# Regrouping the output matmuls of a gated linear attention block: head by head instead of pairs of heads

### What is the reference?

```python
def step(state, inp):
    qi, ki, vi, gi = inp
    b = jnp.cumsum(gi, axis=-2)
    b_last = b[..., -1:, :]
    q_t = qi * jnp.exp(b)
    k_t = ki * jnp.exp(-b)
    att = jnp.where(mask, jnp.einsum('bhld,bhmd->bhlm', q_t, k_t), 0.0)
    o = jnp.einsum('bhld,bhde->bhle', q_t, state) + jnp.einsum('bhlm,bhme->bhle', att, vi)
    k_dec = ki * jnp.exp(b_last - b)
    state = state * jnp.exp(b_last)[..., 0, :, None] + jnp.einsum('bhld,bhle->bhde', k_dec, vi)
    return state, o
```

### Which lines change?

The output matmuls are issued head by head. Before, each pair of heads had the two full-row matmuls and then four state matmuls whose halves of the rows alternate (`r` is the inner loop). After, each head has its full-row matmul, and its two state matmuls follow in the same half of the rows. Operands, places in PSUM, the number of matmuls, the waits and the signal at the end stay as they are.

```diff
-                    for p in range(2):
-                        for r in range(2):
-                            h = 2 * p + r
-                            pe.matmul(PS[:, 2 + r, p * 128:p * 128 + 128], GVT[:, b, h * 128:h * 128 + 128],
-                                      ATT[:, n % 2, (2 * r + p) * 128:(2 * r + p) * 128 + 128], start=True, stop=False)
+                    for h in range(4):
+                        p, r = divmod(h, 2)
+                        o = PS[:, 2 + r, p * 128:p * 128 + 128]
+                        pe.matmul(o, GVT[:, b, h * 128:h * 128 + 128], ATT[:, n % 2, (2 * r + p) * 128:(2 * r + p) * 128 + 128], start=True, stop=False)
                         for k in range(2):
                             half = k if z == 0 else 1 - k
-                            for r in range(2):
-                                at = p * 128 + half * 64
-                                last = pe.matmul(PS[:, 2 + r, at:at + 64],
-                                                 ST[64 * r:64 * r + 64, (2 * n + k) % 6, p * 128:p * 128 + 128],
-                                                 QT[64 * r:64 * r + 64, p, b * 128 + half * 64:b * 128 + half * 64 + 64],
-                                                 start=False, stop=(k == 1))
+                            st = ST[64 * r:64 * r + 64, (2 * n + k) % 6, p * 128:p * 128 + 128]
+                            last = pe.matmul(o[:, half * 64:half * 64 + 64], st,
+                                             QT[64 * r:64 * r + 64, p, b * 128 + half * 64:b * 128 + half * 64 + 64],
+                                             start=False, stop=(k == 1))
                     last.then_inc(sem("gla_o"), 1)
```

### What does the profiler show before the change?

One profiled execution on the slowest core, in us unless ns is written; L12 is line 12 of the kernel. 1 busy time (PEld: TensorE's weight loads), 2 busy tenths in 40 slices (PEclk: granted clock), 3 DMA queues, 4 the chain that ended last, 5 costly groups with the idle time before them and its releaser, 6 DMA issues.

```text
span 2737.7 us, 33024 instructions
## 1 busy us (share of the span) xinstructions
PE 2512.5 (92%) x12668; PEld 1822.4 (67%) x12668; DVE 1093.5 (40%) x1820; ACT 936.5 (34%) x1538; POOL 341.1 (12%) x236
## 2 busy tenths in 40 slices
PE   6999789989988997899999999998989989999898
PEld 3888554346646885666577647887867754688786
DVE  3000333444221002564243625666444463466644
ACT  3121224444212114553322614333242362333323
POOL 0333000110004335000100000001430000100042
PEclk7999789999998999999999999999999999999999
DMA  6222141100012220112222022332322201233231
GB/s 254 62 63 66 56 170 62 39 16 1 24 39 63 67 64 16 62 47 99 69 85 77 2 63 89 94 92 85 93 77 85 77 1 41 83 95 97 85 92 47
DMA packets 51866, 191.53 MB, mean 70 GB/s; under 512 B 5755, under 2 KB 6139, under 8 KB 51484
## 3 DMA queue, kind: packets, MB, share of 16 engines
q1 hardware_dynamic: 51740, 189.77, 21.8%
HBM read 187.65 MB, written 2.10 MB: 69 GB/s over the span
## 4 chain that ended last, share of the span: by engine, by line
PE 84%; DVE 6%; ACT 6%; issue 2%; POOL 1%; DMA 1%; SPq 0%; DVEq 0%; ACTq 0%; POOLq 0%
PE PS L263 9%; PE PS L516 6%; PE PS L518 6%; PE PS L517 6%; PE PS L491 5%; PE PS L492 5%; PE PS L493 5%; PE PS L1342 5%; PE PS L1369 3%; PE PS L1922 3%; PE PS L1923 3%; PE PS L1924 3%; PE PS L1355 3%; PE PS L694 2%; PE PS L850 2%
## 5 line engine op out<-in xcount | busy, mean ns | idle before, releaser
L491 PE MATMUL PS<-HN_HI,W_HALF 128*128 128x512 f32 (+1 forms) x800 | 278.5, 348 | 25.9 <-POOL W_HALF L466 24.0
L516 PE MATMUL PS<-H_HI,W_SPLIT 128*128 128x512 f32 x704 | 280.5, 398 | 6.6 <-DVE W_SPLIT L2218 6.6
L518 PE MATMUL PS<-H_HI,W_SPLIT 128*128 128x512 f32 x704 | 278.7, 396 | 0.0
L493 PE MATMUL PS<-HN_HI,W_HALF 128*128 128x512 f32 (+1 forms) x800 | 278.6, 348 | 0.0
L492 PE MATMUL PS<-HN_LO,W_HALF 128*128 128x512 f32 (+1 forms) x800 | 278.5, 348 | 0.0
L517 PE MATMUL PS<-H_LO,W_SPLIT 128*128 128x512 f32 x704 | 278.4, 395 | 0.0
L263 PE MATMUL PS<-SB,WT 128*128 128x512 f32 (+1 forms) x640 | 250.1, 553 | 6.2 <-DVE SB L1492 4.1
L466 POOL TENSOR_TENSOR W_HALF<-WT,W_HALF 128x512 fp32r<-128x512 f32 x116 | 155.9, 1345 | 594.4 <-ACT W_HALF L452 594.4
L263 PEld LDWEIGHTS PS<-SB,WT 128*128 128x128 f32 x640 | 121.9, 191 | 132.5 <-issue 122.1
L405 ACT ACTIVATE W_SPLIT<-WT 128x1024 fp32r<-128x1024 f32 x88 | 93.0, 1059 | 299.6 <-PE PS L518 262.8
L544 DVE COPY SB<-PS 128x768 f32<-128x768 f32 (+2 forms) x29 | 25.6, 884 | 418.0 <-PE PS L493 418.0
(11 more groups left out here) (243 smaller groups left out, 4367.7 us busy)
## 6 DMA issues: line engine op xcount, KB each, us to landing
WT<-weights SPq DMA_DIRECT2D x329, 512.0 KB, 3.6
SB<-rpb SPq DMA_DIRECT2D x16, 512.0 KB, 4.1
XT<-tokens SPq DMA_DIRECT2D x4, 768.0 KB, 11.0
out<-HT SPq DMA_DIRECT2D x4, 512.0 KB, 2.6
SB<-late SPq DMA_DIRECT2D x1, 1280.0 KB, 6.1
SB<-con SPq DMA_DIRECT2D x1, 1184.0 KB
SB<-late SPq DMA_DIRECT2D x1, 512.0 KB, 8.4
SB<-vec SPq DMA_DIRECT2D x1, 237.5 KB, 2.9
```

Source lines behind the costliest of these rows:

```text
L491: pe.matmul(dst, hi, HN_HI[:, c, at:end], start=(c == 0), stop=False)
L493: last = pe.matmul(dst, lo, HN_HI[:, c, at:end], start=False, stop=(c == KC - 1))
L516: pe.matmul(PS[:, s, :], hi, H_HI[:, c, :], start=(c == 0), stop=False)
L518: last = pe.matmul(PS[:, s, :], lo, H_HI[:, c, :], start=False, stop=(c == KC - 1))
```

### What were the times without the change?

| | |
|---|---|
| time, median of 3 runs | 2739.5 us (2738.07 to 2740.35) |
| profiled execution, its own time | 2739.5 us |
| its span in the trace | 2737.7 us |
| TensorE matmul busy | 2512.5 us (92%) |
| VectorE, ScalarE, GpSimd busy | 40%, 34%, 12% |
| mean granted TensorE clock | 0.961 |
| chain that ended last | TensorE 84%, VectorE 6%, ScalarE 6%, waits on DMA 1% |

### What happened to the run time?

Slower: a run takes 1.4% more time than it did.

The kernel became slower: 2779.1 us against 2739.6 us of the kernel before in the same comparison, a ratio of 1.0144 (95% interval 1.0127 to 1.0163), or 39.6 us. The spans in the two traces differ by 2778.6 - 2737.7 = 40.9 us, and 40.5 us of that lie in TensorE's pieces of the scan. The mean granted clock is 0.952, against 0.961 before.

The account below looks back on a forecast made before the run. TensorE was taken to bound the scan; ten output blocks at the full clock (15.8 us) and two at the lower (5.7 us) sum to 21.5 us more. Put slightly under that sum, the forecast was 2759 us, range 2749 to 2766 us.

Parts of the forecast that it names:

- What sets the end: Scan: TensorE bounds it, output matmuls follow without a gap, 2.46 us a block, and nothing near has slack.
- The cost of a change between full-row and half-row matmuls: Output blocks: about 0.26 to 0.31 us behind a group's last start; eight changes instead of four, 4.04 us a block.
- cheaper case: Output blocks: state passes of one half follow at half the 0.11 us distance, making the sum about 12 us.
- Lost overlap or more changes: Output blocks: the change removes overlap of the row halves and doubles changes from four to eight, 1.58 us more a block.
- The rival of no change: Output blocks: next head's loads and passes enter the emptying half; 0.18 us more a block, about 2742 us; within 0.2%: 0.07.
- The step that failed: the granted clock: Output blocks: ten at the full clock give 15.8 us, two at the lower one, scaled by 4.40 / 2.46, 5.7 us.

### Why the prediction named the direction and the passes, and missed the time

**What sets the end.** The prediction said that TensorE bounds the scan and nothing near it can take up a longer block. That held: the chain there is TensorE after as before, and what the blocks lost arrived at the end (40.9 us between the spans, 40.5 of them in the scan's TensorE pieces).

**The cost of a change between full-row and half-row matmuls.** The prediction took 0.26 to 0.31 us from the last start of a group of matmul records (two for each matmul) to the first of the next, against 0.11 us between records of one group, and twice as many changes. It gave 0.42 us for two full-row records and 0.59 for four state records of one half, 4.04 us a block; measured were 0.42, 0.58 and 4.01. The twelve blocks at the clocks of before come to 20.8 us more, where 21.5 were predicted. Its cheaper case, half-row records at half that distance for about 12 us more, did not come. One reading was off without harm: it gave 0.60 us from the first start of a group to the next group for both kinds, but four full-row records take 0.64, and its sum used the 0.31 that follows from that. The Trainium skill, on the page TensorEngine Tiling (Array Packing), section Key Properties, says that a change of the tiling mode drains TensorE; this trace agrees, with 0.15 to 0.2 us at each change (0.26 to 0.31 less the 0.11 between records). The gap behind each group is not a wait for the sum in PSUM: it stands just as well where the next head's full-row matmul writes to another place, and where full-row work followed full-row work, in the unchanged kernel with two-column full-row matmuls put ahead of the outputs, the weight loads went on 0.11 us apart.

**Lost overlap or more changes.** The prediction named both. With the halves issued one after the other but no full-row matmul between them, the kernel took 2738.6 us, ratio 1.0004 to the kernel before, and eight records still took 0.60 us. So alternating them in the program is worth nothing here; the overlap is lost because the full-row matmul of the next head stands between the halves. Of the 1.55 us more a block, eight state records that no longer run beside eight others are 8 x 0.11 = 0.9 us, and the four more changes are the other 0.7 (an estimate from these figures).

**The rival of no change.** It held that the next head's loads run into the emptying half, so that the changes cost nothing, for 2742 us. The eight groups each end with the same gap as before, so it fell.

**The step that failed: the granted clock.** The prediction carried the clock of the kernel before into the sum: ten blocks at full speed, two at half, and no term for the lines around. Measured, the clock fell to half in every one of the eight modulation stretches (matmuls for later layers, behind eight of the output blocks), 28.7 us in place of 19.4; in the kernel before, four of them ran at full speed. It fell as well in the last output block of each direction, a part of the second, the two-column matmuls behind that, some scores and updates, and the start of the backward direction's gate sums. All this is 19.7 us, nearly as much as the longer blocks. By this sum the time without the fall of the clock would have been about 2759 us, the predicted one; with it, it is 13 us above the range. A range that ended at 2766 us had no room for it, though the trace of before already showed some of these stretches at 3.1 to 3.2 us.

**Why the clock fell.** Work as long as the regrouping's, put into the unchanged kernel as matmuls of two columns ahead of each output block, cost 48 us, 24 of them the filler itself, and left one modulation stretch of eight at full speed. Work somewhat longer, but of 512 columns, cost 23 us and left four of eight at full speed, as many as the unchanged kernel has, and nearly all of the output blocks. So the fall does not belong to the order of the output matmuls as such, nor did length alone bring it; what TensorE did in the time before made the difference. The regrouping stretches the same matmuls over 4.01 us in place of 2.46, and the clock falls behind them, from 1.00 in an output block to 0.51 in the stretch that follows. The Trainium skill, on the page TensorE: Matmul & The Clock Gate, section "Part 1: The HAM clock gate (the "warmup" mystery)", says that the slow state is the default and that activity lifts it; the trace of the kernel before agrees, with 0.50 in the first output block of the backward direction, soon behind a 9.5 us wait of TensorE, and 1.00 in the second. The changed kernel's fall came behind an output block in which the records count TensorE as busy all through.

In the changed kernel itself denser work gave only a part back (modulation stretches of 22.4 to 24.8 us in place of 28.7), and the times rose all the same, to 2789.0 and 2790.3 us. Single traces differ as well: with the halves one after the other, at no cost in time, six stretches ran at full speed and two did not. So the regrouping is what brought the clock down, as the two traces and the times show; by which property of the longer blocks it does so is argued from the two kinds of added matmuls and not shown in the changed kernel, and why just some stretches recover stays open.

**The main cause**, then: with each head's full-row matmul put between the state matmuls of the two halves, the halves no longer run side by side and a block has eight changes of the array's division (full rows or half rows) in place of four, 1.55 us more a block at the full clock and 20.8 us in all. Behind the longer blocks TensorE's clock falls to half in stretches that had run at full speed, 19.7 us more, most of it in lines that the change does not touch.

### What carries over to other kernels?

Count the changes between full-row and part-row matmuls in a chain of small ones, not the matmuls: put those of one division together, and let those of different row halves stand side by side without a full-row one between them; whether they alternate did not matter here. When a change stretches a block of small matmuls near lines where the trace already shows both levels of the clock, give the clock a term of its own, priced by the same lines at both levels in the trace (here 1.92 and 3.6 us). Look at the granted clock of the lines behind the change as well as of those in it.

### What was not expected of the hardware?

- The eight state records took 0.59 us with the halves alternating and 0.60 us with all of one half ahead of the other, while four records of one half alone took 0.58 us.
- In the changed kernel the clock fell to half behind a block of 3.95 us in which the trace counts TensorE as busy throughout and 1.34 us of two-column matmuls with a pause of 0.35 us. The same pause stood ahead of a stretch at full speed in the kernel before.
- Added full-row matmuls of two columns cost twice what matmuls of 512 columns cost in their place, 48 against 23 us, though they were the shorter of the two at the full clock (1.65 against 1.91 us a block).
